# Two-layer hybrid backbone on eight cores: where the first norm of each layer is scaled and applied during the projections

## The chip, the cores and the metric

The kernel runs on the 8 cores of one Trainium2 chip. Each core works on its own 1536 tokens and needs nothing from the other cores. The metric is the device time in microseconds (us) of the slowest core, for one execution of the whole program.

Per core there are five instruction streams: TensorE (PE in the profile; its weight loads are PEld), VectorE (DVE), ScalarE (ACT), GpSimd (POOL) and SyncE (SP). They run independently and meet at semaphores.

## The reference

Two layers, each of which begins with a norm, a modulation and one combined projection; the change lies in this part:

```
h  = rmsnorm(x, norm1_g) * (1 + scale1) + shift1      # modulation: silu(c) @ w_ada + b_ada
z  = h @ w_in                                         # q, k, v, mLSTM, Fourier and gate columns
qa = rope(rmsnorm(q) * q_norm_g);  ka = rope(rmsnorm(k) * k_norm_g)   # rotary on latent tokens only
...                                                   # attention, mLSTM, Fourier, merge, output projection
x  = x + gate2 * ((silu(fg) * fv) @ w_ffn_out)        # SwiGLU FFN
```

A core has 512 context tokens (two sequences of 256) and 1024 latent tokens, a model width of 1024 and an FFN width of 2816.

## The kernel before, in words

**Tiling.** x lies transposed in SBUF as `xT`, [128 channels, token block, channel chunk k, 512 tokens]: 3 token blocks (`NT`) with 8 chunks each. The blocks are taken in the order `ORD = [1, 2, 0]`, so the position o = 0, 1, 2 means the two latent blocks and then the context block. The projections run over 12 tiles of 128 tokens, in the order `TORD`: tiles at positions 0 to 7 are latent, 8 to 11 are context.

**The norm.** `ni` counts the norms; 0 and 2 are the first norms of the two layers. For each chunk (o, k), VectorE multiplies x by the reciprocal root in `nrs` (`dve_scale`, L1818), and ScalarE applies scale and shift and writes bf16 into `hT` (`act_affine`, L1467), from which TensorE projects. Between the two lies a buffer that `scaled` picks: for (ni, o) = (0, 0) the eight tiles `nx`, otherwise the pair `ntmp`, used by k modulo 2. VectorE's count of scaled chunks is the semaphore `n_tm`, ScalarE's count of written chunks is `n_hT`; with two buffers, VectorE waits for `n_hT` before it reuses one.

**The start.** `dve_begin` copies the transposed x out of PSUM, scales the eight chunks of block 0 into `nx`, adds the biases to four slabs of the modulation (`dve_ada`, L1792, after TensorE's products at L946), derives `modd` (L1809), and applies four of the eight chunks of block 0 itself (L1783); ScalarE applies the other four. A memset of a column of `Vaug` (L1859) follows, on which GpSimd waits before it issues its next loads. TensorE's first projection (L983) waits for eight written chunks and for the loads of `wq` and `wkv`.

**The projection loop** (`pe_qkv`, `act_qkv`, `dve_qkv`, `pool_projections`), once for every tile n, in program order on each engine:

- TensorE: project tile n+1 into a pair of PSUM banks (L983, L985), a side product (L1079 or L1043), then the transposes of tile n-2 (L966, L969). A bank pair is used again once VectorE has divided the tile two before it (`q_md`).
- ScalarE: squares of tile n (L1485, L1486), a copy of v (L1487), the root (L1493), then the affine steps listed for n, then copies of a side product and of transposed tiles.
- VectorE: sums of the squares (L1833), the gains of tile n-1 (L1856, L1857), the division of tile n (L1840, L1846, L1848), then the scalings listed for n. Two rows of gate preactivations (L1890, L1892) come once in four tiles.
- GpSimd: rotary embedding of tile n (L824 to L829, six tensor_tensor) once its gains are done, and a plain cast (L816) for the context tiles; after the last one it issues the next weight loads.

`NORM_AT[l]` lists which chunks (o, k) are scaled, and applied, at tile n of layer l. In layer 0 blocks 1 and 2 are done there (16 chunks, in tiles 0 to 5), in layer 1 only block 2 (8 chunks, in tiles 0 to 3), because blocks 0 and 1 were done beside the FFN before it. After the loop comes the attention of the layer, whose scores (L1125) wait for every tile; in layer 0 ten more slabs of modulation weights are loaded beside it into one buffer.

Of the kernel before, what the change touches and what calls it, by code (L numbers as in the profile page):

```python
# [6 lines left out]
F32 = mybir.dt.float32  # L7
# [76 lines left out]
for si, (s0, Ts, is_s) in enumerate(SEQS):  # L84
    n = Ts // 128
# [25 lines left out]
def _side(l, kind, args, bank):  # L111
# [8 lines left out]
ADA_IDX = {w: n for n, w in enumerate([(0, s) for s in range(4)] + ADA_F)}  # L120


NORM_AT = [{n: [(1 + n // 3, k) for k in ((0, 1, 2), (3, 4, 5), (6, 7))[n % 3]] for n in range(6)},
           {n: [(2, 2 * n), (2, 2 * n + 1)] for n in range(4)}]
NORM_BESIDE = {8 * o + 10 + n: [(o, 2 * n), (o, 2 * n + 1)] for o in range(2) for n in range(4)}


# [194 lines left out]
class Kernel:  # L322
# [10 lines left out]
    def at(self, name, off, shape, dt):  # L333

        return self.nc.alloc_sbuf_tensor_at(name, list(shape), dt, offset=self.base + off)
# [41 lines left out]
    def memory(self, st):  # L377
        self.base, end = ARENA
        at = self.at
        o = 0  # L380
# [25 lines left out]
        Y = X + 49152  # L406
# [17 lines left out]
            self.nrs.append([at("nrs%d_%d" % (s, i), n0 + 6144 + 2048 * i, [128, 512], F32) for i in range(2)])  # L424
        self.nrs[0].append(at("nrs0_2", Y + 78848, [128, 512], F32))
        self.nx = [at("nx%d" % k, Y + 49152 + 2048 * k, [128, 512], F32) for k in range(8)]

        self.qT = at("qT", Y, [128, 4, T], BF16)
        self.kT2 = at("kT2", Y + 12288, [128, 4, T + 256], BF16)
# [1027 lines left out]
        act.activation(out=rs[:], in_=rs[:], func=AF.Exp, scale=-0.5).then_inc(self.n_rt, 1)  # L1457

    def scaled(self, ni, o, k):
        return self.nx[k] if (ni, o) == (0, 0) else self.ntmp[ni % 2][k % 2]  # L1460

    def act_affine(self, act, ni, o, k):
        l, nt = ni // 2, block_of(ni, o)
# [6 lines left out]
    def act_qkv(self, act, l):  # L1470
        eps = self.pv[:, PV_EPS:PV_EPS + 1]
        if l == 0:
            act.wait_ge(self.modd_set, 2)
            for k in range(0, 8, 2):
                self.act_affine(act, 0, 0, k)
        act.wait_ge(self.q_on, l + 1)

        def first(n):
            m, t = 12 * l + n, TORD[n]
            i2 = n % 2  # L1480
            bq, bkv = self.banks[2 * i2], self.banks[2 * i2 + 1]
            act.wait_ge(self.q_ps, m + 1)
            if n >= 2:
                act.wait_ge(self.q_ss, m - 1)
            act.activation(out=self.sqqk[i2][:, 0:512], in_=bq[:], func=AF.Square)  # L1485
            act.activation(out=self.sqqk[i2][:, 512:768], in_=bkv[:, 0:256], func=AF.Square).then_inc(self.q_sq, 1)  # L1486
            act.copy(out=self.Vaug[:, t if t < 4 else t + 2, :, 0:64], in_=bkv[:, 256:512].rearrange("p (h d) -> p h d", d=64))  # L1487
            if t < 4:
                if 4 * l + t >= 2:
                    act.wait_ge(self.d_ov[i2], 16 * (2 * l + t // 2))  # L1490
                act.copy(out=self.vst[i2][:], in_=bkv[:, 256:512]).then_inc(self.q_vst, 1)
            act.wait_ge(self.q_ss, m + 1)
            act.activation(out=self.ssq[i2][:], in_=self.ssq[i2][:], func=AF.Sqrt, scale=1.0 / 64, bias=eps).then_inc(self.q_rt, 1)  # L1493
# [12 lines left out]

        for n in range(TILES):
            first(n)
            for o, k in NORM_AT[l].get(n, []):
                self.act_affine(act, 2 * l, o, k)  # L1510
            if n == 1:
                turned(0)
                turned(1)
            if n >= 1:
                for it in P_SIDE[l][n - 1]:
                    if it.kind == "u":
                        self.act_side(act, l, "u", it)
            if n >= 3:
                turned(n - 1)
        for n in range(TILES - 1, TILES + 2):  # L1520
            turned(n)
# [245 lines left out]
    def dve_begin(self, dve):  # L1767
        dve.memset(self.onesb[:], 1.0)
        for n, t in enumerate(TORD):
            dve.wait_ge(self.x_tr, 2 * n + 2)  # L1770
            dve.tensor_copy(out=self.xT[:, t // 4, 4:8, (t % 4) * 128:(t % 4 + 1) * 128],
                            in_=self.banks[(2 * n + 1) % 4][:].rearrange("p (a b) -> p a b", b=128)).then_inc(self.x_dve, 1)
            if n in (9, 11):
                for k in range(4 * (n // 10), 4 * (n // 10) + 4):
                    self.dve_scale(dve, 0, 0, k)
        dve.wait_ge(self.d_pv, 16)
        for s in range(4):
            self.dve_ada(dve, 0, s, self.banks[7][:, 0:8], self.ada_ps, ADA_IDX[0, s] + 1, self.ada_ev)
# [33 lines left out]
    def dve_scale(self, dve, ni, o, k):  # L1812
        i = 24 * ni + o * 8 + k
        if k == 0:
            dve.wait_ge(self.n_rt, 3 * ni + o + 1)
        if i >= 10:
            dve.wait_ge(self.n_hT, i - 1)
        dve.tensor_tensor(out=self.scaled(ni, o, k)[:], in0=self.xc(k, block_of(ni, o)), in1=self.nrs_of(ni, o)[:],  # L1818
                          op=ALU.mult).then_inc(self.n_tm, 1)
# [524 lines left out]
```

## Time and profile before

| | us |
|---|---|
| median of 3 runs | 1919.81 |
| the profiled execution | 1914.06 |
| its span, slowest core (core 5) | 1912.5 |
| the spans of the 8 cores | 1902.4 to 1912.5 |
| busy: PE, DVE, ACT, POOL | 1691.5, 696.0, 724.5, 412.7 |

The span runs from the first to the last instruction of a core; the 1.6 us between it and the execution's own time lie around it. Busy times of the engines overlap. All rows further down are of core 5 unless they say otherwise, with times from the start of its span.

### The profile page before, as it was taken

To read this page: it belongs to the slowest core of one execution; us is meant where nothing else is said; L and a number is where in the kernel's file an instruction comes from. 1 tells how busy PE (TensorE), PEld (TensorE's weight loads), DVE (VectorE), ACT (ScalarE), POOL (GpSimd) and SP (SyncE) were. 2 spreads that over 40 slices of the span, in tenths; PEclk is the share of its full clock that TensorE was granted. 3 is DMA by queue.
4 is the path that set the end of the run, shared out by engine and by line. 5 is a ranking of instruction groups with operands and counts; after the bars stand their busy time and mean duration, and the time that the engine had idled before them with its cause. 6 is when DMAs were issued, how large, how long until landed. Compare 5 with 4: busy or idle time off the path is not lost.

```text
span 1912.5 us, 29550 instructions; the slowest of 8 cores (1902.4 to 1912.5 us)
## 1 busy us (share of the span) xinstructions
PE 1691.5 (88%) x10584; PEld 790.9 (41%) x10584; DVE 696.0 (36%) x1119; ACT 724.5 (38%) x1156; POOL 412.7 (22%) x443
## 2 busy tenths in 40 slices
PE   5578877878989899999998876798999999999999
PEld 3233333334444344444443333343444434444454
DVE  2364662114553522111134746522554451222111
ACT  4356554533342711111233575675234361111111
POOL 1263000003745001111002700000664401000100
PEclk8788988989999999999999989999899999999999
DMA  9935217678345529977535053134626536533711
GB/s 221 114 133 91 30 17 130 124 126 221 59 93 126 68 34 125 115 99 83 91 71 98 15 78 45 24 80 119 172 46 176 67 45 70 71 45 31 88 51 55
DMA packets 196956, 169.58 MB, mean 89 GB/s; under 512 B 57984, under 2 KB 184320, under 8 KB 194256
## 3 DMA queue, kind: packets, MB, share of 16 engines
q0 software_dynamic: 153072, 95.59, 38.9%
q1 hardware_dynamic: 43744, 72.11, 11.9%
q8 instruction: 89, 1.46, 0.3%
q14 instruction: 51, 0.42, 0.1%
HBM read 229.08 MB, written 34.19 MB: 138 GB/s over the span
## 4 chain that ended last, share of the span: by engine, by line
PE 72%; DVE 8%; DMA 7%; issue 5%; ACT 5%; POOL 3%; another core or an unknown queue 1%; SPq 0%; DVEq 0%; ACTq 0%; POOLq 0%
PE bank L1361 24%; PE bank L1389 12%; PE bank L1053 8%; DMA wb<-w_ada 4%; PE bank L1334 4%; PE bank L1303 4%; PE bank L1063 3%; PE bank L1071 2%; PE bank L1125 2%; PE bank L1139 2%; PE bank L1079 2%; DVE ntmp L1818 1%; PE bank L1295 1%; PE bank L946 1%; PE bank L940 1%
## 5 line engine op out<-in xcount | busy, mean ns | idle before, releaser
L1361 PE MATMUL bank<-hT,wb 128*128 128x512 bf16 x2112 | 461.2, 381 | 6.4 <-DVE hid L2203 6.4
L1361 PEld LDWEIGHTS bank<-hT,wb 128*128 128x128 bf16 x2112 | 206.5, 98 | 256.4 <-issue 12.1
L1389 PE MATMUL bank<-hid,f2w 128*128 128x512 bf16 x1056 | 235.4, 379 | 1.0 <-DVE modT L1792 1.0
L2203 DVE TENSOR_TENSOR hid<-bank,fsl 128x512 bf16<-128x512 f32 x132 | 91.1, 692 | 364.8 <-ACT fsl L1734 364.8
L1530 ACT ACTIVATE PT<-bank 128x1024 bf16<-128x1024 f32 x176 | 179.5, 1025 | 113.7 <-PE bank L1125 112.1
L1734 ACT ACTIVATE fsl<-bank 128x512 bf16<-128x512 f32 x132 | 78.7, 598 | 371.9 <-PE bank L1361 371.0
L1053 PE MATMUL bank<-hT,wb 128*128 128x512 bf16 x768 | 202.8, 402 | 10.9 <-DVE gab L1950 6.3
L1389 PEld LDWEIGHTS bank<-hid,f2w 128*128 128x128 bf16 x1056 | 103.3, 98 | 120.5 <-issue 1.0
L1442 ACT ACTIVATE nsq<-xT 128x512 bf16<-128x512 f32 x96 | 59.3, 628 | 142.3 <-DVE xT L2214 90.9
L1053 PEld LDWEIGHTS bank<-hT,wb 128*128 128x128 bf16 x768 | 71.8, 102 | 98.3 <-issue 36.0
L2214 DVE SCALAR_TENSOR_TENSOR xT<-bank,modT,xT 128x512 f32<-128x512 f32 x48 | 36.1, 751 | 196.5 <-PE bank L1389 196.5
L755 POOL DMA_DIRECT2D wb<-w_f x44 | 38.7, 888 | 311.0 <-PE bank L1361 266.1
L1334 PE MATMUL bank<-merged,wb 128*128 128x512 bf16 x384 | 90.0, 379 | 3.2 <-DVE prm L2182 3.2
L983 PE MATMUL bank<-wb,hT 128*128 128x512 bf16 x192 | 53.7, 430 | 42.5 <-DVE qkn L1848 21.5
L1303 PE MATMUL bank<-hT,wb 128*128 128x512 bf16 x384 | 89.7, 379 | 0.0
L1467 ACT ACTIVATE hT<-ntmp,modT,modd 128x512 bf16<-128x512 f32 x88 | 69.6, 812 | 45.6 <-DVE ntmp L1818 45.6
L1079 PE MATMUL bank<-hT,wb 128*128 128x512 bf16 x288 | 74.7, 398 | 9.1 <-DVE cvp L1985 9.1
L1125 PE MATMUL bank<-qT,kT 64*128 64x512 bf16 (+1 forms) x384 | 73.3, 395 | 7.5 <-ACT PT L1530 4.4
L705 POOL DMA_DIRECT2D wb<-w_in x22 | 19.7, 904 | 270.6 <-PE bank L1099 113.6
L1818 DVE TENSOR_TENSOR ntmp<-xT,nrs 128x512 f32<-128x512 f32 x88 | 70.7, 826 | 20.0 <-ACT nrs L1457 16.6
L1139 PE MATMUL bank<-Vaug,PT 128*128 128x65 bf16 x1408 | 76.9, 200 | 0.0
L1139 PEld LDWEIGHTS bank<-Vaug,PT 128*128 128x128 bf16 x1408 | 58.6, 101 | 43.9 <-issue 38.3
(206 smaller groups left out, 2126.3 us busy)
## 6 DMA issues: line engine op xcount, KB each, us to landing
wb<-w_f POOLq DMA_DIRECT2D x44, 512.0 KB, 9.5
wb<-w_in POOLq DMA_DIRECT2D x20, 1024.0 KB, 15.3
wb<-w_ada POOLq DMA_DIRECT2D x20, 1024.0 KB, 11.9
xs<-xT SPq DMA_DIRECT2D x6, 2048.0 KB, 6.4
fsc<-gfb SPq DMA_DIRECT2D x48, 256.0 KB, 4.5
part<-fsc SPq DMA_DIRECT2D x8, 1536.0 KB, 12.7
xT<-xs SPq DMA_DIRECT2D x6, 2048.0 KB, 17.0
f2w<-w_f POOLq DMA_DIRECT2D x16, 704.0 KB, 17.8
```

The costliest lines, as they stand in the source:

```text
L1053: mm = pe.matmul(bank[:], lhsT=wv[:, k, (j % 4) * 128:(j % 4 + 1) * 128], rhs=self.hT[:, nt, k, :], start=(k == 0), stop=(k == 7))
L1079: mm = pe.matmul(bank[:], lhsT=wv[:, k, c * 128:(c + 1) * 128], rhs=self.hT[:, nt, k, :], start=(k == 0), stop=(k == 7))
L1125: mm = pe.matmul(banks[2 * (u % 2) + e][:, c * LB:(c + 1) * LB], lhsT=self.kT2[e * 64:e * 64 + 64, g, k0:k0 + 128], rhs=self.qT[e * 64:e * ...
L1139: mm = pe.matmul(banks[4 + e][:, lt * 65:(lt + 1) * 65], lhsT=self.PT[u % 4][:, e, c * LB + lt * 128:c * LB + (lt + 1) * 128], rhs=self.Va ...
L1303: mm = pe.matmul(bank[:], lhsT=gv[:, k, (j % 4) * 128:(j % 4 + 1) * 128], rhs=self.hT[:, nt, k, :], start=(k == 0), stop=(k == 7))
L1334: mm = pe.matmul(banks[g % 6][:], lhsT=wov[:, k, (j % 4) * 128:(j % 4 + 1) * 128], rhs=self.merged[:, PARTS.index((k, nt)), 0, :], start=( ...
L1361: mm = pe.matmul(banks[(2 * i + gv) % 6][:], lhsT=wv[:, k, c0:c0 + 128], rhs=self.hT[:, nt, k, :], start=(k == 0), stop=(k == 7))
L1389: mm = pe.matmul(banks[FBANK[g % 5]][:], lhsT=self.f2w[j][:, k, :], rhs=self.hid[:, k, nt * 512:(nt + 1) * 512], start=(k == 0), stop=(k = ...
L1530: act.activation(out=self.PT[u % 4][:].rearrange("p e x -> p (e x)"), in_=self.pairs[u % 2][:], func=AF.Exp, scale=0.125).then_inc(self.a_ ...
L1734: act.activation(out=self.fsl[i % 2][:], in_=self.banks[(2 * i) % 6][:], func=AF.Silu).then_inc(self.h_sl, 1)
L1818: dve.tensor_tensor(out=self.scaled(ni, o, k)[:], in0=self.xc(k, block_of(ni, o)), in1=self.nrs_of(ni, o)[:], op=ALU.mult).then_inc(self.n ...
L2203: dve.tensor_tensor(out=self.hid[:, j, nt * 512:(nt + 1) * 512], in0=self.banks[(2 * i + 1) % 6][:], in1=self.fsl[i % 2][:], op=ALU.mult). ...
```

## The change

Three things move, and nothing is added or removed: the number of instructions of each engine is the same, and each chunk is scaled once and applied once.

- In layer 0 the eight chunks of block 1 are scaled in `dve_begin`, behind those of block 0 and ahead of the modulation's slabs, into eight tiles of their own (`nx1`, over the memory that held the loaded x and that later holds q and k). ScalarE applies them at tiles 0, 1 and 2 (`NORM_HELD`).
- In layer 0 the chunks of block 2 are scaled two at a time at tiles 1 to 4, where it was up to three at tiles 3 to 5.
- In both layers ScalarE applies what `NORM_AT` lists one tile later than VectorE scales it.

```diff
--- before.py
+++ after.py
@@ -120,8 +120,8 @@
 ADA_IDX = {w: n for n, w in enumerate([(0, s) for s in range(4)] + ADA_F)}
 
 
-NORM_AT = [{n: [(1 + n // 3, k) for k in ((0, 1, 2), (3, 4, 5), (6, 7))[n % 3]] for n in range(6)},
-           {n: [(2, 2 * n), (2, 2 * n + 1)] for n in range(4)}]
+NORM_AT = [{n + 1: [(2, 2 * n), (2, 2 * n + 1)] for n in range(4)}, {n: [(2, 2 * n), (2, 2 * n + 1)] for n in range(4)}]
+NORM_HELD = {0: (6, 7, 0), 1: (1, 2, 3), 2: (4, 5)}
 NORM_BESIDE = {8 * o + 10 + n: [(o, 2 * n), (o, 2 * n + 1)] for o in range(2) for n in range(4)}
 
 
@@ -424,6 +424,8 @@
             self.nrs.append([at("nrs%d_%d" % (s, i), n0 + 6144 + 2048 * i, [128, 512], F32) for i in range(2)])
         self.nrs[0].append(at("nrs0_2", Y + 78848, [128, 512], F32))
         self.nx = [at("nx%d" % k, Y + 49152 + 2048 * k, [128, 512], F32) for k in range(8)]
+
+        self.nx1 = [at("nx1_%d" % k, Y + 2048 * k, [128, 512], F32) for k in range(8)]
 
         self.qT = at("qT", Y, [128, 4, T], BF16)
         self.kT2 = at("kT2", Y + 12288, [128, 4, T + 256], BF16)
@@ -1457,7 +1459,9 @@
         act.activation(out=rs[:], in_=rs[:], func=AF.Exp, scale=-0.5).then_inc(self.n_rt, 1)
 
     def scaled(self, ni, o, k):
-        return self.nx[k] if (ni, o) == (0, 0) else self.ntmp[ni % 2][k % 2]
+        if ni == 0 and o < 2:
+            return (self.nx, self.nx1)[o][k]
+        return self.ntmp[ni % 2][k % 2]
 
     def act_affine(self, act, ni, o, k):
         l, nt = ni // 2, block_of(ni, o)
@@ -1506,7 +1510,10 @@
 
         for n in range(TILES):
             first(n)
-            for o, k in NORM_AT[l].get(n, []):
+            if l == 0:
+                for k in NORM_HELD.get(n, ()):
+                    self.act_affine(act, 0, 1, k)
+            for o, k in NORM_AT[l].get(n - 1, []):
                 self.act_affine(act, 2 * l, o, k)
             if n == 1:
                 turned(0)
@@ -1773,6 +1780,8 @@
             if n in (9, 11):
                 for k in range(4 * (n // 10), 4 * (n // 10) + 4):
                     self.dve_scale(dve, 0, 0, k)
+        for k in range(8):
+            self.dve_scale(dve, 0, 1, k)
         dve.wait_ge(self.d_pv, 16)
         for s in range(4):
             self.dve_ada(dve, 0, s, self.banks[7][:, 0:8], self.ada_ps, ADA_IDX[0, s] + 1, self.ada_ev)
@@ -1813,7 +1822,7 @@
         i = 24 * ni + o * 8 + k
         if k == 0:
             dve.wait_ge(self.n_rt, 3 * ni + o + 1)
-        if i >= 10:
+        if i >= 18:
             dve.wait_ge(self.n_hT, i - 1)
         dve.tensor_tensor(out=self.scaled(ni, o, k)[:], in0=self.xc(k, block_of(ni, o)), in1=self.nrs_of(ni, o)[:],
                           op=ALU.mult).then_inc(self.n_tm, 1)
```

VectorE, at the start of layer 0, before: the scalings of block 0 (`nx`) end, and the slabs (`modT`) follow.

```order
L1818 TENSOR_TENSOR nx_88<-xT,nrs_0_73 128x512
L1818 TENSOR_TENSOR nx_89<-xT,nrs_0_73 128x512
L1792 TENSOR_TENSOR modT<-bank,pv 128x8 [waits d_pv,ada_ps]
L1792 TENSOR_TENSOR modT<-bank,pv 128x8 [waits ada_ps] x3
L1809 SCALAR_TENSOR_TENSOR modd<-modT,pv 128x8 [waits ada_ev]
L1809 SCALAR_TENSOR_TENSOR modd<-modT,pv 128x8
```

The same place in the changed kernel (first and last two of the eight new scalings):

```order
L1827 TENSOR_TENSOR nx_89<-xT,nrs_0_73 128x512
L1827 TENSOR_TENSOR nx_0_90<-xT,nrs_1_74 128x512 [waits n_rt]
L1827 TENSOR_TENSOR nx_1_91<-xT,nrs_1_74 128x512
...
L1827 TENSOR_TENSOR nx_6_96<-xT,nrs_1_74 128x512
L1827 TENSOR_TENSOR nx_7_97<-xT,nrs_1_74 128x512
L1801 TENSOR_TENSOR modT<-bank,pv 128x8 [waits d_pv,ada_ps]
L1801 TENSOR_TENSOR modT<-bank,pv 128x8 [waits ada_ps] x3
L1818 SCALAR_TENSOR_TENSOR modd<-modT,pv 128x8 [waits ada_ev]
```

The eight scalings now stand between the last one of block 0 and the first slab.

VectorE in layer 0, from the division of tile 0 to the scalings at tile 1, before:

```order
L1865 CAST wgb<-wg_raw 128x8x12 [waits g_ch,d_wg]
L1865 CAST wgb<-wg_raw 128x8x12 x3
L1818 TENSOR_TENSOR ntmp_0_71<-xT,nrs_1_74 128x512 [waits n_rt]
L1818 TENSOR_TENSOR ntmp_1_72<-xT,nrs_1_74 128x512
L1818 TENSOR_TENSOR ntmp_0_71<-xT,nrs_1_74 128x512 [waits n_hT]
L1833 TENSOR_REDUCE ssq_107<-sqqk_97 128x12 [waits q_sq]
L1856 TENSOR_TENSOR qkn_98<-qkn_98,pv 128x512 [waits q_md]
L1857 TENSOR_TENSOR qkn_98<-qkn_98,pv 128x256
L1840 RECIPROCAL ssq_107<-ssq_107 128x12 [waits q_rt]
L1846 TENSOR_TENSOR qkn_99<-bank,ssq_107 128x512 [waits q_rc]
L1848 TENSOR_TENSOR qkn_99<-bank,ssq_107 128x256
L1818 TENSOR_TENSOR ntmp_1_72<-xT,nrs_1_74 128x512 [waits n_hT]
```

The same place in the changed kernel:

```order
L1874 CAST wgb<-wg_raw 128x8x12 [waits g_ch,d_wg]
L1874 CAST wgb<-wg_raw 128x8x12 x3
L1842 TENSOR_REDUCE ssq_115<-sqqk_105 128x12 [waits q_sq]
L1865 TENSOR_TENSOR qkn_106<-qkn_106,pv 128x512 [waits q_md]
L1866 TENSOR_TENSOR qkn_106<-qkn_106,pv 128x256
L1849 RECIPROCAL ssq_115<-ssq_115 128x12 [waits q_rt]
L1855 TENSOR_TENSOR qkn_107<-bank,ssq_115 128x512 [waits q_rc]
L1857 TENSOR_TENSOR qkn_107<-bank,ssq_115 128x256
L1827 TENSOR_TENSOR ntmp_0_71<-xT,nrs_2_81 128x512 [waits n_rt]
L1827 TENSOR_TENSOR ntmp_1_72<-xT,nrs_2_81 128x512
```

The scalings that waited for ScalarE (`n_hT`) are gone from this place; two of block 2 stand there, with a wait for `n_rt` alone.

ScalarE in layer 1, tiles 0 and 1, before:

```order
L1493 ACTIVATE ssq_106<-ssq_106,pv 128x12 [waits q_ss]
L1467 ACTIVATE hT<-ntmp_0_71,modT,modd 128x512 [waits n_tm]
L1467 ACTIVATE hT<-ntmp_1_72,modT,modd 128x512 [waits n_tm]
L1485 ACTIVATE sqqk_97<-bank 128x512 [waits q_ps]
L1486 ACTIVATE sqqk_97<-bank 128x256
L1487 CAST Vaug<-bank 128x4x64
L1493 ACTIVATE ssq_107<-ssq_107,pv 128x12 [waits q_ss]
L1467 ACTIVATE hT<-ntmp_0_71,modT,modd 128x512 [waits n_tm]
L1467 ACTIVATE hT<-ntmp_1_72,modT,modd 128x512 [waits n_tm]
L1505 COPY kT_91<-bank 128x4x128 [waits q_tq] x2
```

The same place in the changed kernel:

```order
L1497 ACTIVATE ssq_114<-ssq_114,pv 128x12 [waits q_ss]
L1489 ACTIVATE sqqk_105<-bank 128x512 [waits q_ps]
L1490 ACTIVATE sqqk_105<-bank 128x256
L1491 CAST Vaug<-bank 128x4x64
L1497 ACTIVATE ssq_115<-ssq_115,pv 128x12 [waits q_ss]
L1471 ACTIVATE hT<-ntmp_0_71,modT,modd 128x512 [waits n_tm]
L1471 ACTIVATE hT<-ntmp_1_72,modT,modd 128x512 [waits n_tm]
L1509 COPY kT_99<-bank 128x4x128 [waits q_tq] x2
```

The affine steps of the chunks that VectorE scales at tile 0 now stand behind the root of tile 1.

## Rows read from the trace of the kernel before

**Rows 1.** The page, part 4: shares of the chain that ended last, by line.

```profile
PE bank L1361 24%; PE bank L1389 12%; PE bank L1053 8%; DMA wb<-w_ada 4%; PE bank L1334 4%; PE bank L1303 4%; PE bank L1063 3%; PE bank L1071 2%; PE bank L1125 2%; PE bank L1139 2%; PE bank L1079 2%; DVE ntmp L1818 1%; PE bank L1295 1%; PE bank L946 1%; PE bank L940 1%
```

**Rows 2.** Windows of core 5: busy us of each engine, granted clock, DMA share, GB/s.

```profile
0.00:71.00 71.00, 33.59 (x248) 22.88 (x248) 16.27 (x34) 29.88 (x49) 12.51 (x20) 0.75 1.07 198
71.00:169.00 98.00, 75.56 (x427) 33.89 (x429) 64.03 (x100) 47.58 (x101) 54.07 (x55) 0.88 0.36 97
169.00:470.00 301.00, 235.42 (x2011) 107.71 (x2008) 110.42 (x182) 156.13 (x222) 27.13 (x35) 0.87 0.59 106
...
1019.00:1103.00 84.00, 69.80 (x412) 32.03 (x412) 55.55 (x90) 40.63 (x92) 50.16 (x54) 0.94 0.13 38
```

**Rows 3.** Timeline, core 5, VectorE, start: start, us, engine, line, tiles, idle before.

```profile
45.35 2.49 DVE L1818 TENSOR_TENSOR nx<-xT,nrs 128x512 f32<-128x512 f32 x4
52.76 0.17 DVE L1792 TENSOR_TENSOR modT<-bank,pv 128x8 f32<-128x8 f32 x1 [4.92 <-PE bank L946]
...
59.92 0.10 DVE L1859 MEMSET Vaug<- 128x56 bf16 x1
```

**Rows 4.** Timeline, core 5, ScalarE, start.

```profile
51.76 0.63 ACT L1457 ACTIVATE nrs<-nrs 128x512 f32<-128x512 f32 x1
...
57.67 2.94 ACT L1467 ACTIVATE hT<-nx,modT,modd 128x512 bf16<-128x512 f32 x4 [3.98 <-DVE modd L1809]
```

**Rows 5.** Timeline, core 5, TensorE: first projection, and the fifth tile's.

```profile
71.12 3.57 PE L983 MATMUL bank<-wb,hT 128*128 128x512 bf16 x8 [14.23 <-DMA wb<-w_in]
...
104.67 3.57 PE L983 MATMUL bank<-wb,hT 128*128 128x512 bf16 x8 [6.67 <-ACT hT L1467]
```

**Rows 6.** Timeline, core 7, ScalarE, start.

```profile
58.61 2.93 ACT L1467 ACTIVATE hT<-nx,modT,modd 128x512 bf16<-128x512 f32 x4 [3.98 <-DVE modd L1809]
```

**Rows 7.** Timeline, core 7, TensorE: first projection.

```profile
69.47 3.44 PE L983 MATMUL bank<-wb,hT 128*128 128x512 bf16 x8 [11.64 <-DMA wb<-w_in]
```

**Rows 8.** Timeline, core 5, VectorE, first layer's tiles.

```profile
84.03 1.29 DVE L1818 TENSOR_TENSOR ntmp<-xT,nrs 128x512 f32<-128x512 f32 x2
...
88.19 0.95 DVE L1833 TENSOR_REDUCE ssq<-sqqk 128x12 f32<-128x768 f32 x1 [1.77 <-ACT sqqk L1486]
...
91.26 3.89 DVE L1818 TENSOR_TENSOR ntmp<-xT,nrs 128x512 f32<-128x512 f32 x3
97.88 0.95 DVE L1833 TENSOR_REDUCE ssq<-sqqk 128x12 f32<-128x768 f32 x1 [2.74 <-ACT sqqk L1486]
...
122.69 0.73 DVE L1890 TENSOR_SCALAR gi<-bank,pv 64x512 f32<-64x512 f32 x1
...
139.49 1.08 DVE L1857 TENSOR_TENSOR qkn<-qkn,pv 128x256 f32<-128x256 f32 x1
```

**Rows 9.** Timeline, core 5, ScalarE, third tile's step.

```profile
95.24 0.81 ACT L1467 ACTIVATE hT<-ntmp,modT,modd 128x512 bf16<-128x512 f32 x1 [0.46 <-DVE ntmp L1818]
...
96.90 0.61 ACT L1485 ACTIVATE sqqk<-bank 128x512 f32<-128x512 f32 x1
```

**Rows 10.** Timeline, core 5, GpSimd: rope starts of tiles; L816 follows the last.

```profile
90.23 0.86 POOL L824 TENSOR_TENSOR rta<-qkn,pv 128x384 f32<-128x384 f32 x1 [24.90 <-DVE qkn L1857]
...
127.66 0.86 POOL L824 TENSOR_TENSOR rta<-qkn,pv 128x384 f32<-128x384 f32 x1 [2.20 <-DVE qkn L1857]
...
142.65 0.86 POOL L824 TENSOR_TENSOR rta<-qkn,pv 128x384 f32<-128x384 f32 x1 [0.20 <-POOL qkr L829]
...
149.10 0.86 POOL L824 TENSOR_TENSOR rta<-qkn,pv 128x384 f32<-128x384 f32 x1 [0.20 <-POOL qkr L829]
...
155.14 0.82 POOL L816 CAST qkr<-qkn 128x768 bf16<-128x768 f32 x1
```

**Rows 11.** Timeline, core 5, VectorE, second layer, second tile.

```profile
1032.62 0.95 DVE L1833 TENSOR_REDUCE ssq<-sqqk 128x12 f32<-128x768 f32 x1 [1.87 <-ACT sqqk L1486]
```

**Rows 12.** Timeline, core 5, GpSimd, second layer: first rope, and after the last.

```profile
1034.65 0.86 POOL L824 TENSOR_TENSOR rta<-qkn,pv 128x384 f32<-128x384 f32 x1 [14.81 <-DVE qkn L1857]
...
1092.49 0.82 POOL L816 CAST qkr<-qkn 128x768 bf16<-128x768 f32 x1
```

## The prediction, made before the changed kernel was run

> **What bounds the kernel now.** I read the chain that ended last first [rows 1]. Its large shares are TensorE's lines in the FFN and the merge, which the change does not touch; of the touched part it shows the scaling (`ntmp`, L1818) with 1%, about 19 us, though that line's instructions are cheap. So the scaling sits on the path at some place. The windows by stage [rows 2] say which: in the projections of layer 0 (71 to 169 us) TensorE is busy 75.6 of 98 us and no other engine is over 64.0, in those of layer 1 (1019 to 1103) TensorE is busy 69.8 of 84. No engine is full; engines wait for each other in turn.
>
> The timelines show the turn. In layer 0 VectorE's sum of tile 1 starts at 88.19, its scalings at 91.26 (3.07 us of sums, gains and division), and the next sum at 97.88, after 2.74 us in which it waited for ScalarE's squares [rows 8]. ScalarE meanwhile applied the third chunk as soon as VectorE had scaled it (95.24), and only then came to two copies and the squares (96.90) [rows 9]. Scaling, affine, squares, sum: VectorE and ScalarE alternate, and a tile costs the sum of both. GpSimd's rope of a tile, which needs the gains, starts at 90.23 for tile 0, 127.66 for tile 4, and at 142.65 and 149.10 for tiles 6 and 7; the cast behind the last starts at 155.14 [rows 10]. The later ones are 6.45 apart and the last takes 6.04: there GpSimd is the limit, earlier a tile took (127.66 - 90.23) / 4 = 9.36. TensorE's transposes and the attention's scores follow the last ropes in a fixed order, so I take the end of the last rope as the end of this stage.
>
> **Part 1: the eight scalings at the start.** The reciprocal root of block 1 is ready at 51.76 + 0.63 = 52.39 [rows 4], and VectorE idled 4.92 us before the first slab's bias at 52.76 [rows 3]. Four scalings of block 0 took 2.49 just before [rows 3], 0.62 each; beside a rope three took 3.89 [rows 8], 1.3 each. So the bounds for eight are 5.0 and 10.4 us, and I take 5.0, since no rope runs here. They end at 57.4; the slabs, a handshake between TensorE and VectorE, move by 4.6 us, and with them `modd`, the eight applied chunks (ScalarE's last ends at 57.67 + 2.94 = 60.61 [rows 4], now 65.2) and the memset at 59.92 [rows 3], for which GpSimd's queue waits before it issues the loads of old values, `wvo` and constants. Those loads are wanted only in the attention.
>
> What hides this: TensorE's first projection starts at 71.12 after 14.23 us of waiting for weights [rows 5]. The cover is 10.5 us. Core 7 has the least: 58.61 + 2.93 = 61.54 [rows 6] against 69.47 [rows 7], 7.9 us; 4.6 leaves 3.3. Cost 0. At the upper bound the slabs would move by 10.0, and core 7 would lose 10.0 - 7.9 = 2.1 us.
>
> **Part 2: layer 0's tiles.** Step by step, with S(n) the start of the sum of tile n and R(n) the start of its rope. Tile 0 goes as before up to 84.03, where VectorE came to its first scaling [rows 8]; now the sum of tile 1 stands there. The squares that it needs are behind three affine steps of chunks scaled long ago, 0.82 each [rows 9] with no wait between them, and should be done by 84. S(1) = 84.2 (before 88.19), so R(0) = 90.23 - 4.0 = 86.2. At tile 1: 3.07 for sum, gains, division, then two scalings beside a rope, 2.6: S(2) = 89.9. ScalarE reaches its squares of tile 2 at about 89 (three affine steps, two copies), so it no longer decides.
> Tiles 2, 3 and 4: now the gains run beside a rope too. The 256-wide one takes 1.08 there [rows 8]; for the pair I add 1.0. A step is 3.07 + 1.0 + 2.6 = 6.7, and with two handshakes some 7.0. S(3) = 96.9, S(4) = 103.9, and tile 4 has the two gate rows after it, 0.73 + 0.76 = 1.5 [rows 8]: S(5) = 112.4. ScalarE's own step has nine instructions of at most 0.82 and mostly about 0.6 [rows 9], some 5 us, and a wait for the sum (0.95 [rows 8]): 6, hidden behind VectorE's 7.
> The rope of tile 4 needs its gains, which stand behind the sum of tile 5: R(4) = 112.4 + 0.95 + 1.5 = 114.9, against 127.66. By GpSimd alone, with 6.8 for a rope that meets four such instructions, it would be 86.2 + 4 x 6.8 = 113.4, so both are near the limit. From there no scaling is left and ropes run at 6.45: end = 114.9 + 3 x 6.45 + 6.04 = 140.3, against 155.14 [rows 10]. Gain 14.8.
> TensorE's 6.7 us of waiting for `hT` before the fifth tile's projection (104.67) [rows 5] go too: that projection can start after the division of tile 2, near 94. They are inside the 14.8, not added.
>
> **Part 3: layer 1's tiles.** Nothing is moved to an earlier stage; only the affine steps come later. VectorE idled 1.87 us before the sum of tile 1 at 1032.62, for squares that stood behind two affine steps [rows 11]; that goes, so S(1) = 1030.75 and R(0) = 1034.65 - 1.87 = 1032.8 [rows 12]. S(2) = 1030.75 + 3.07 + 2.6 = 1036.4, S(3) = 1043.4, S(4) = 1050.4. R(3), behind the gains, is 1050.4 + 0.95 + 2.0 = 1053.4; tile 4 scales nothing, so R(4) = R(3) + 6.8 = 1060.2, and end = 1060.2 + 3 x 6.45 + 6.04 = 1085.6, against 1092.49 [rows 12]. Gain 6.9.
>
> **The sum.** 14.8 + 6.9 - 0 = 21.7 us. Behind both stages everything is released by counts, not by a clock: the next weight loads are issued by GpSimd after its last cast, and the slabs (`wb<-w_ada`, 4% of the chain [rows 1]) wait for a buffer that the attention's own products free. So the attention moves as a whole. The profiled execution would go from 1914.06 to 1892.4. It was 0.3% under the median of the runs, 1919.81; against that median I predict 1919.8 - 21.7 = 1898.1.
>
> Bounds of the step. Below: if scalings cost GpSimd and VectorE nothing extra, ropes run at 6.45 from R(0); layer 0 ends at 86.2 + 7 x 6.45 + 6.04 = 137.4, layer 1 at 1032.8 + 51.2 = 1084.0: gain 17.7 + 8.5 = 26.2, time 1893.6. Above: the port rival below.
>
> **Rivals.**
> *Port.* VectorE's two gains and two scalings of a tile now all run beside a rope, where before the gains mostly came between ropes. If each waited for a whole operation of the rope (six in 6.45 us, so 1.0 each) the four would take 4 x 1.6 and the step 0.9 + 6.4 + 1.3 = 8.6 instead of 7.0. Three steps in layer 0 and two in layer 1: 5 x 1.6 = 8 us less gain: 13.7, time 1906. For it: three took 3.89 beside a rope, twice their time alone. Against: even there each waited 0.7, not 1.0.
> The Trainium skill, SBUF — State Buffer, "Who interferes with whom", says that a VectorE instruction with two SBUF inputs contends with a GpSimd one that reads SBUF, and that the one that comes second blocks fully. By that rule this rival's 1906 would stand if each came just after a rope operation's start; the 3.89 agrees with a block of part of an operation.
> *Given back.* The attention of layer 0 doesn't move because its loads end when they did: layer 0's 14.8 are lost and 6.9 stay, time 1913. Against: none of those loads is issued before the last rope.
> *Clock, in favour.* The attention of layer 0 (169 to 470) had a granted clock of 0.87 with TensorE busy 235.4 us [rows 2]; a smoother start at 0.92 would give another 235.4 x (1 - 0.87 / 0.92) = 12.8 us, time 1885.
> *Clock, against.* The same at work to the other side: where TensorE enters the attention after another pattern of waits and the clock of those 301 us falls to the 0.75 of the start, TensorE's work grows by 235.4 x (0.87 / 0.75 - 1) = 37.7, time 1936, slower than before. It decides from 235.4 x (0.87 / c - 1) = 21.7, so c = 0.80. Against: the projections had 0.88 and will wait less.
> *Cover.* The eight scalings take 10.4 us and the first projection slips by 2.1: time 1900.
> *No effect.* Squares wait for something else, such as TensorE's projection: time 1920. Against: the idle time that goes is put down to `ntmp` and `sqqk` in the rows, not to TensorE [rows 8, 9, 11].
>
> **How the numbers follow.** Main case 0.63; port 0.14; given back 0.05; clock in favour 0.08; clock against 0.03; cover 0.04; no effect 0.03. The time is the main case's, 1898. The range, 1887 to 1909, holds main, port, cover and a good part of the clock's gain, some 0.84, and takes in the bounds 1893.6 and 1906 with some 4 us for the difference between runs. 2% of 1920 is 38 us, about what a measurement of this kernel can tell from no change. No case but an unnamed one gives 38 us of gain, and the slower case gives 16: faster by over 2% 0.02, within 2% 0.97, slower by over 2% 0.01.
>
> **What the profile after would show.** Right: a first projection still at 70 to 71 us behind weights; sums of tile 1 near 84; no wait of VectorE for squares in tiles 1 to 4 and none of ScalarE for scalings; ropes at 6.5 to 7.1 us in tiles 0 to 4; last rope's end near 140 and first scores near 154; in layer 1 a stage 7 us shorter; the attention as long as before. Wrong: sums still behind squares, steps over 8 us in both layers, or an attention longer by what the projections gave.

## The result, and the profile after

Some executions of either kernel fall into a slower state, in which the cores of one die show a lower granted clock, and the times here leave them out. The changed kernel takes 1898.4 us (median; 1896.9 to 1900.1), the kernel before it 1919.8 (1919.5 to 1922.5): a ratio of 0.9885, 95% interval 0.9865 to 0.9904. The medians are 21.4 us apart, the ratio stands for 22.1, and its interval for 18 to 26; 21.7 were forecast. The profiled execution took 1900.05 us, and its slowest core is now core 6. The rows of before [rows 2 to 12] are of core 5, those of [rows 6, 7] of core 7, so a comparison goes by lengths of stages, not by clock times.

I cut every core's trace at the same events. The layer 0 stage is from the first projection matmul to the cast behind the last rope, the layer 1 stage likewise, the attention from its first scores to GpSimd's first multiplication of the block behind it (`kw`). In us, the mean of eight cores and the range:

| stage | before | after | difference |
|---|---|---|---|
| start, up to the first projection | 70.4 (69.5-71.4) | 70.4 (69.8-71.7) | 0 |
| layer 0 | 83.7 (83.1-84.9) | 69.4 (68.8-70.0) | -14.3 (forecast -14.8) |
| attention of layer 0 | 273.3 (267.6-277.6) | 273.6 (268.6-279.4) | +0.3 |
| layer 1 | 73.4 (73.3-73.6) | 66.8 (66.77-66.81) | -6.6 (forecast -6.9) |
| attention of layer 1 | 232.6 (232.1-233.1) | 230.6 (229.6-231.1) | -2.0 |
| the stages between and behind, both layers | 573.8 and 573.4 | 574.6 and 576.0 | +3.4 |
| a core's span | 1908.3 (1902.4-1912.5) | 1888.6 (1882.7-1898.5) | -19.7 |

Between last cast and first scores lie another 14 us that hardly change. The two slowest cores differ by less than the medians, 1912.5 - 1898.5 = 14.0. In each of these two single executions the slowest core is the one with the longest attention in layer 0, 277.6 us before and 279.4 after, and the one after also has some 577.7 in each untouched stage, at the upper end of what the cores show (571.7 to 577.7). The means over cores are the better measure of a stage.

The windows of core 6 of the changed kernel by stage (busy us of TensorE, its weight loads, VectorE, ScalarE, GpSimd; granted clock; DMA share; GB/s):

```profile
69.80:152.60 82.80, 69.13 (x424) 31.86 (x425) 61.26 (x92) 46.25 (x101) 55.26 (x57) 0.97 0.44 116
152.60:432.00 279.40, 212.06 (x1827) 96.63 (x1827) 97.14 (x156) 149.87 (x210) 14.58 (x18) 0.87 0.58 95
...
1009.70:1090.20 80.50, 68.72 (x426) 32.05 (x428) 60.83 (x92) 41.84 (x95) 53.96 (x57) 0.98 0.14 40
```

Against [rows 2]: TensorE's work in the projections reads 69.1 where it read 75.6, at a granted clock of 0.97 where it had 0.88. No engine is full here either: GpSimd has 55 of 83 us, VectorE 61.

VectorE, core 6, from the start to the fourth tile (start, us, engine, line, tiles, idle before); it answers [rows 3, 8]:

```profile
53.37 4.91 DVE L1827 TENSOR_TENSOR nx<-xT,nrs 128x512 f32<-128x512 f32 x8 [4.66 <-ACT nrs L1459]
...
82.11 0.95 DVE L1842 TENSOR_REDUCE ssq<-sqqk 128x12 f32<-128x768 f32 x1
82.98 0.68 DVE L1865 TENSOR_TENSOR qkn<-qkn,pv 128x512 f32<-128x512 f32 x1
83.58 0.42 DVE L1866 TENSOR_TENSOR qkn<-qkn,pv 128x256 f32<-128x256 f32 x1
...
85.18 2.61 DVE L1827 TENSOR_TENSOR ntmp<-xT,nrs 128x512 f32<-128x512 f32 x2
87.72 0.94 DVE L1842 TENSOR_REDUCE ssq<-sqqk 128x12 f32<-128x768 f32 x1
88.58 1.32 DVE L1865 TENSOR_TENSOR qkn<-qkn,pv 128x512 f32<-128x512 f32 x1
89.81 1.22 DVE L1866 TENSOR_TENSOR qkn<-qkn,pv 128x256 f32<-128x256 f32 x1
...
94.80 0.94 DVE L1842 TENSOR_REDUCE ssq<-sqqk 128x12 f32<-128x768 f32 x1
...
101.94 0.94 DVE L1842 TENSOR_REDUCE ssq<-sqqk 128x12 f32<-128x768 f32 x1
...
114.60 0.95 DVE L1842 TENSOR_REDUCE ssq<-sqqk 128x12 f32<-128x768 f32 x1 [0.33 <-ACT sqqk L1490]
```

The eight scalings take 4.91 us, at the lower bound. The sum of tile 1 (82.11, 12.3 us behind the first projection; before, on core 5, 17.1) and those of tiles 2 and 3 have no bracket: VectorE waits for squares only from tile 6 on (114.60), there 0.33 us. The two gains beside a rope take 1.32 and 1.22, where alone (82.98, 83.58) they take 0.68 and 0.42; two scalings take 2.61, 1.3 each. Sums are 94.80 - 87.72 = 7.1 us apart. In the kernel before, the sums of tiles 1 to 5 follow each other at 8.0 to 10.3 us.

ScalarE, core 6; it answers [rows 9]:

```profile
90.37 1.51 ACT L1471 ACTIVATE hT<-ntmp,modT,modd 128x512 bf16<-128x512 f32 x2
...
95.84 0.30 ACT L1497 ACTIVATE ssq<-ssq,pv 128x12 f32<-128x12 f32 x1 [2.48 <-DVE ssq L1842]
...
111.06 0.30 ACT L1497 ACTIVATE ssq<-ssq,pv 128x12 f32<-128x12 f32 x1 [4.38 <-DVE ssq L1842]
```

The two chunks applied at 90.37 are those scaled at 85.18, and follow without a wait. The idle time now stands before the root, 2.48 to 4.38 us: ScalarE is ahead and waits for VectorE's sum.

TensorE, core 6; it answers [rows 5]:

```profile
58.50 0.99 PE L948 MATMUL bank<-scT,adab 128*128 128x2 bf16 x32 [4.97 <-DVE modT L1801]
...
69.81 3.57 PE L985 MATMUL bank<-wb,hT 128*128 128x512 bf16 x8 [7.49 <-DMA wb<-w_in]
...
92.55 1.89 PE L985 MATMUL bank<-wb,hT 128*128 128x512 bf16 x8 [0.81 <-DVE qkn L1857]
...
152.61 1.04 PE L1127 MATMUL bank<-qT,kT 64*128 64x256 bf16 x8 [1.53 <-ACT kT L1509]
```

The slabs' step (58.50) now waits 4.97 for VectorE, and the first projection 7.49 for weights instead of 14.23: what the scalings took came out of that cover. The fifth tile's projection (92.55) waits 0.81, before 6.67. The first scores stand at 152.61, 153.5 in the mean of the cores (154 was forecast).

GpSimd, core 6: starts of ropes (of tiles 0 to 5), two later operations of the first rope, and the cast behind the last rope; it answers [rows 10]:

```profile
84.14 0.86 POOL L826 TENSOR_TENSOR rta<-qkn,pv 128x384 f32<-128x384 f32 x1 [13.15 <-DVE qkn L1866]
...
88.48 0.85 POOL L830 TENSOR_TENSOR rtb<-qkn,pv 128x384 f32<-128x384 f32 x1
89.48 1.27 POOL L831 TENSOR_TENSOR qkr<-rta,rtb 128x384 bf16<-128x384 f32 x1
91.23 0.87 POOL L826 TENSOR_TENSOR rta<-qkn,pv 128x384 f32<-128x384 f32 x1 [0.48 <-DVE qkn L1866]
...
98.38 0.87 POOL L826 TENSOR_TENSOR rta<-qkn,pv 128x384 f32<-128x384 f32 x1 [0.55 <-DVE qkn L1866]
...
105.87 0.87 POOL L826 TENSOR_TENSOR rta<-qkn,pv 128x384 f32<-128x384 f32 x1 [0.90 <-DVE qkn L1866]
...
113.21 0.87 POOL L826 TENSOR_TENSOR rta<-qkn,pv 128x384 f32<-128x384 f32 x1 [0.55 <-DVE qkn L1866]
...
119.67 0.86 POOL L826 TENSOR_TENSOR rta<-qkn,pv 128x384 f32<-128x384 f32 x1 [0.20 <-POOL qkr L831]
...
138.93 0.83 POOL L818 CAST qkr<-qkn 128x768 bf16<-128x768 f32 x1
```

The starts are 7.1 to 7.5 apart up to tile 4, each behind a gain that came 0.5 to 0.9 late (`<-DVE qkn`), then 6.5, behind GpSimd's own last operation. Here GpSimd and VectorE are both near their limit.

The two operations in the middle show what VectorE loses. The gain that starts at 88.58 ends at 88.58 + 1.32 = 89.90, 0.57 behind the end of the rope operation that was under way (88.48 + 0.85 = 89.33); the one that starts at 89.81 ends at 91.03, 0.28 behind the end of the next (89.48 + 1.27 = 90.75). This holds without exception in layer 0 of the changed kernel, on all eight cores: the 64 scalings and 56 wide gains that start during a rope operation end 0.55 to 0.61 us behind its end, the 64 narrow gains 0.28 to 0.29. So each waits for the rest of the operation that is under way and then runs. The sum (one input, 0.94 at 87.72) and the division (one input in PSUM, 0.69 at 91.27) run beside the rope at their usual length.

### The profile page after: what moved, and what is told of

It is laid out like the page before. It is cut to its first block, busy times and chain, and to the rows that moved or that the text cites. A ratio compares the mean times of both kernels' runs of the same rounds, so it can differ in the third digit from the quotient of the medians.

```text
span 1898.5 us, 29542 instructions; the slowest of 8 cores (1882.7 to 1898.5 us)
## 1 busy us (share of the span) xinstructions
PE 1694.6 (89%) x10584; PEld 793.3 (42%) x10584; DVE 701.9 (37%) x1119; ACT 721.9 (38%) x1156; POOL 413.6 (22%) x443
## 4 chain that ended last, share of the span: by engine, by line
PE 74%; DVE 7%; DMA 5%; issue 5%; ACT 4%; POOL 3%; another core or an unknown queue 0%; DVEq 0%; ACTq 0%; SPq 0%; POOLq 0%
PE bank L1363 24%; PE bank L1391 12%; PE bank L1055 8%; DMA wb<-w_ada 4%; PE bank L1305 4%; PE bank L1336 4%; PE bank L1065 3%; PE bank L1073 2%; PE bank L1127 2%; PE bank L1141 2%; PE bank L1081 2%; PE bank L1297 1%; PE bank L948 1%; DMA xtmp<-xin 1%; PE bank L942 1%
## 5 line engine op out<-in xcount | busy, mean ns | idle before, releaser
L1081 PE MATMUL bank<-hT,wb 128*128 128x512 bf16 x288 | 74.6, 398 | 9.2 <-DVE cvp L1994 9.1
L707 POOL DMA_DIRECT2D wb<-w_in x22 | 19.7, 904 | 271.3 <-PE bank L1101 113.5
L896 POOL TENSOR_TENSOR merged<-part,prm 128x512 bf16<-128x512 f32 x48 | 60.8, 1267 | 62.8 <-DVE prm L2191 61.6
L1073 PE MATMUL bank<-wb,hT 128*128 128x512 bf16 x192 | 54.4, 420 | 21.7 <-DVE cvs L1994 14.0
L707 POOL DMA_DIRECT2D wb<-w_ada x20 | 17.7, 886 | 244.6 <-PE bank L948 108.1
```

Source lines behind the costliest of these rows:

```text
L1073: mm = pe.matmul(bank[:], lhsT=self.hc(k, t), rhs=wv[:, k, :], start=(k == 0), stop=(k == 7))
L1081: mm = pe.matmul(bank[:], lhsT=wv[:, k, c * 128:(c + 1) * 128], rhs=self.hT[:, nt, k, :], start=(k == 0), stop=(k == 7))
```

## The experiments

Besides their times, each has its stages read as in the table.

### The lag alone, in layer 1

```diff
             first(n)
-            for o, k in NORM_AT[l].get(n, []):
+            for o, k in NORM_AT[l].get(n - l, []):
                 self.act_affine(act, 2 * l, o, k)
```
(in the kernel before)

> The kernel before with one edit: in layer 1 the affine steps come one tile later, layer 0 is untouched. I measure two stages, each from the first projection to the cast behind the last rope: before they take 83.1 to 84.9 us in layer 0 and 73.3 to 73.6 in layer 1, in the changed kernel 68.8 to 70.0 and 66.8. Theory (VectorE and ScalarE took turns, and the lag alone ends it in layer 1): layer 1's stage is 66.8, layer 0's stays near 83.7, the time falls by about 7 us to 1914. Rival (layer 1's stage got shorter because it began with another clock or other loads after the earlier part had changed): layer 1's stage stays over 72 and the time stays at 1920.

Measured: 1913.9 against 1920.0 of before on that chip, ratio 0.9964 (0.9943 to 0.9985). Layer 0's stage is 83.5 to 84.9, mean 84.2, so not shortened; layer 1's is 66.8 on every core, as in the changed kernel. Core 0 of this kernel, VectorE in layer 1; it answers [rows 11]:

```profile
1038.42 1.29 DVE L1818 TENSOR_TENSOR ntmp<-xT,nrs 128x512 f32<-128x512 f32 x2
1039.62 0.95 DVE L1833 TENSOR_REDUCE ssq<-sqqk 128x12 f32<-128x768 f32 x1
...
1045.22 0.94 DVE L1833 TENSOR_REDUCE ssq<-sqqk 128x12 f32<-128x768 f32 x1
```

The sum of tile 1 (1039.62) stands without a wait behind two scalings; before, it waited 1.87 us there. The next sum stands 5.6 us behind it. Layer 1's 6.6 us come with the lag alone.

### Scaling early, without the lag

```diff
-NORM_AT = [{n + 1: [(2, 2 * n), (2, 2 * n + 1)] for n in range(4)}, ...
+NORM_AT = [{n + 2: [(2, 2 * n), (2, 2 * n + 1)] for n in range(4)}, ...
...
-            for o, k in NORM_AT[l].get(n - 1, []):
+            for o, k in NORM_AT[l].get(n, []):
                 self.act_affine(act, 2 * l, o, k)
```
(in the changed kernel)

> The changed kernel with the lag undone in both layers: block 1 of layer 0 is still scaled at the start, ScalarE's order in layer 0 is that of the changed kernel, but VectorE scales the chunks of block 2 at the same tile at which ScalarE applies them (tiles 2 to 5); layer 1 is as before. Theory (taking turns costs about 1.5 us in each of the four tiles that scale): layer 0's stage is about 73.5, layer 1's 73.4, time about 1910. Rival A (the early scaling is all of layer 0's gain): 69.4. Rival B (the lag is nearly all of it): over 79.

Measured: 1906.2, ratio 0.9933 (0.9906 to 0.9959). Layer 0's stage is 73.6 to 74.6, mean 73.9; layer 1's is 72.9 to 73.2, near the 73.4 of before. Core 1, VectorE, tiles 2 to 4:

```profile
93.69 2.66 DVE L1827 TENSOR_TENSOR ntmp<-xT,nrs 128x512 f32<-128x512 f32 x2
98.61 0.95 DVE L1842 TENSOR_REDUCE ssq<-sqqk 128x12 f32<-128x768 f32 x1 [2.26 <-ACT sqqk L1490]
...
107.64 0.95 DVE L1842 TENSOR_REDUCE ssq<-sqqk 128x12 f32<-128x768 f32 x1 [3.23 <-ACT sqqk L1490]
```

ScalarE, same core, same timeline:

```profile
95.04 0.81 ACT L1471 ACTIVATE hT<-ntmp,modT,modd 128x512 bf16<-128x512 f32 x1 [2.88 <-DVE ntmp L1827]
...
103.09 0.81 ACT L1471 ACTIVATE hT<-ntmp,modT,modd 128x512 bf16<-128x512 f32 x1 [3.13 <-DVE ntmp L1827]
```

The turn of [rows 8, 9] is back: ScalarE waits 2.88 and 3.13 for a scaling, and the next sum 2.26 and 3.23 for squares. So of layer 0's 14.3 us, 83.7 - 73.9 = 9.8 are there with early scaling alone, and the lag adds 73.9 - 69.4 = 4.5. The separation is not quite clean: to undo the lag while ScalarE's order stays, the pairs of block 2 were scaled a tile later, so tile 1 has no scaling here and tile 5 has a pair.

### Where the eight scalings stand

```diff
-        for k in range(8):
-            self.dve_scale(dve, 0, 1, k)
         dve.wait_ge(self.d_pv, 16)
...
         dve.memset(self.Vaug[:, :, :, 64:65], 1.0).then_inc(self.q_on, 1)
+        if l == 0:
+            for k in range(8):
+                self.dve_scale(dve, 0, 1, k)
```

> The changed kernel with the eight scalings of block 1 put behind the memset of Vaug instead of ahead of the slabs, so that the slabs, modd and GpSimd's next loads are as early as before. Theory (the 4.6 us by which the slabs were moved lie under the wait for weights): the first projection still starts at 69.5 to 71.7 and layer 0's stage is 69 to 70. Rival (the moved loads or slabs cost something): the first projection starts over 1 us earlier or the stage is over 1 us shorter.

Measured, one execution: 1893.1. The first projection starts at 69.1 to 71.6, mean 70.3, against 70.4; the layer 0 stage is 68.5 to 69.9. Core 6, VectorE, start:

```profile
52.63 0.17 DVE L1799 TENSOR_TENSOR modT<-bank,pv 128x8 f32<-128x8 f32 x1 [4.93 <-PE bank L948]
...
60.23 0.10 DVE L1866 MEMSET Vaug<- 128x56 bf16 x1
60.77 4.30 DVE L1825 TENSOR_TENSOR nx<-xT,nrs 128x512 f32<-128x512 f32 x7
```

TensorE, same core, same timeline:

```profile
70.63 3.19 PE L985 MATMUL bank<-wb,hT 128*128 128x512 bf16 x7 [13.41 <-DMA wb<-w_in]
```

The slabs are back at 52.6 and TensorE's wait for weights back at 13.4 us, and the projection starts no earlier. Ahead of the slabs or behind them, the eight scalings cost nothing at the first projection or in the stage behind it. That this one execution is 5.3 us under the median of the changed kernel can't be told from the spread of single executions.

### The cover used up

The eight scalings are done twice ahead of the slabs, first into spare tiles that nothing reads.

```diff
+        dve.wait_ge(self.n_rt, 2)
+        dve.wait_ge(self.n_tm, 8)
+        for k in range(8):
+            dve.tensor_tensor(out=self.nx2[k][:], in0=self.xc(k, block_of(0, 1)), in1=self.nrs_of(0, 1)[:], op=ALU.mult)
         for k in range(8):
             self.dve_scale(dve, 0, 1, k)
         dve.wait_ge(self.d_pv, 16)
```

> The changed kernel with the eight scalings of block 1 done twice (first into spare tiles that nobody reads), ahead of the slabs. Theory (the cover has an edge): the slabs move by another 5 us, ScalarE's last chunk of block 0 ends near 71, and the first projection starts at 71 to 72.5 on every core, released by hT and no more by weights, 1 us later than in the changed kernel on the mean; the stage of layer 0 stays 69 to 70. Rival (the projection is held by something else, such as a load behind GpSimd's queue): it moves by the full 5 us, to 75, or not at all.

Measured, one execution: 1898.7. The first projection starts at 70.9 to 72.8, mean 71.6, 1.2 later than in the changed kernel; in the profiled executions of the other kernels here that mean is 70.2 to 71.0. Core 7, ScalarE, start; this and the next fence answer [rows 6, 7]:

```profile
67.87 2.93 ACT L1473 ACTIVATE hT<-nx,modT,modd 128x512 bf16<-128x512 f32 x4 [13.41 <-DVE modd L1824]
```

TensorE, same core, same timeline:

```profile
70.94 3.57 PE L987 MATMUL bank<-wb,hT 128*128 128x512 bf16 x8 [3.85 <-ACT hT L1473]
```

ScalarE's four chunks end at 67.87 + 2.93 = 70.80, 9.3 us later than before the change, and the projection starts behind them at 70.94, where it stood at 69.47 [rows 7]: 9.3 less the cover of 7.9 is 1.4, and 1.5 is measured. That the two agree to a tenth is luck: in the executions with the weights last, core 7's first projection starts anywhere from 69.1 to 71.8. What decides is the wait. On six of the eight cores `hT` is now the last to come; on cores 0 and 5 it is still the weights (`wb<-w_in`, waits of 5.0 and 4.4 us). So the cover has an edge, as the prediction said, and 9.3 us are just beyond it. That every core would wait for `hT` was wrong.

### The rope taken out

GpSimd casts all tiles plainly and rotates none; queries and keys of the latent tiles stay unrotated, so this shows only where the time is.

```diff
-            if t < 4:
+            if t < 12:
                 pool.tensor_copy(out=qr[:], in_=qn[:]).then_inc(self.q_rr, 1)
                 continue
```

> The changed kernel without the rotary embedding: GpSimd makes a plain cast of every tile, 0.83 us instead of 6.0 to 6.9, so q and k of latent tiles are left unrotated. Theory (GpSimd, with VectorE beside it, is what now limits the tiles): layer 0's stage falls from 69.4 to about 60, where TensorE's 5.9 us of work for a tile are next, layer 1's from 66.8 to about 58, and gains and scalings take their time alone (0.6 each). Rival (ScalarE and VectorE still limit each other): the stages stay within 3 us of 69.4 and 66.8.

Measured, one execution: 1878.7. From the first projection to the first scores layer 0 takes 71.7 to 73.0 us, mean 72.3, and 83.1 with ropes; layer 1 takes 71.0 or 71.1, and 80.5 with ropes. The cast of the ninth tile, at which the stages of the table end, comes 55.9 to 57.1 us behind the first projection in layer 0 and 55.2 in layer 1. About 60 and 58 were expected, so both stages shrank by some 3 us more. Core 1, VectorE, tiles 1 and 2:

```profile
85.09 1.28 DVE L1827 TENSOR_TENSOR ntmp<-xT,nrs 128x512 f32<-128x512 f32 x2
87.31 0.95 DVE L1842 TENSOR_REDUCE ssq<-sqqk 128x12 f32<-128x768 f32 x1 [0.94 <-ACT sqqk L1490]
88.18 0.68 DVE L1865 TENSOR_TENSOR qkn<-qkn,pv 128x512 f32<-128x512 f32 x1
88.78 0.42 DVE L1866 TENSOR_TENSOR qkn<-qkn,pv 128x256 f32<-128x256 f32 x1
```

TensorE, same core, same timeline:

```profile
85.62 1.89 PE L985 MATMUL bank<-wb,hT 128*128 128x512 bf16 x8
...
91.47 1.90 PE L985 MATMUL bank<-wb,hT 128*128 128x512 bf16 x8
...
96.66 0.39 PE L968 MATMUL bank<-identb,qkr 128*128 128x128 bf16 x4
96.97 0.41 PE L971 MATMUL bank<-identb,qkr 128*64 128x128 bf16 x8
97.32 1.90 PE L985 MATMUL bank<-wb,hT 128*128 128x512 bf16 x8
```

Two scalings take 1.28 us, not 2.61, and the gains 0.68 and 0.42, not 1.32 and 1.22: the same instructions in the same order, with no rope beside them. TensorE's tiles come 5.85 apart, and from 83.9 to 103 it has no idle time at all. So what the changed kernel spends above that, 7.1 us in tiles 1 to 4 and 6.5 in the later ones, is GpSimd's rope and what VectorE loses beside it, and TensorE is the next limit.

### Block 2 scaled ahead too, in both layers

This edit goes at what is left, the scalings beside the ropes: none stands in the loop's tiles 1 to 4 any more. Five chunks of block 2 come behind the memset of `Vaug`, three behind the first sum, into six spare tiles and the two of `ntmp`.

```diff
...
         dve.memset(self.Vaug[:, :, :, 64:65], 1.0).then_inc(self.q_on, 1)
+        for k in range(5):
+            self.dve_scale(dve, 2 * l, 2, k)
...
             sums(n)
+            if n == 0:
+                for k in range(5, 8):
+                    self.dve_scale(dve, 2 * l, 2, k)
...
-            for o, k in NORM_AT[l].get(n, []):
-                self.dve_scale(dve, 2 * l, o, k)
```

> The changed kernel, and in both layers block 2 is scaled ahead of the tiles too: five chunks behind the memset of Vaug, three behind the sum of tile 0, where VectorE waits for the root; they go to six spare tiles and the two of ntmp, so no tile of the loop scales anything. The affine steps stay where they are. Theory (behind the turns that went, a rope that meets two gains and two scalings takes 7.1 instead of the 6.45 that it takes with the gains alone, and VectorE's step is as long): layer 0's stage falls from 69.4 to about 65.6, layer 1's from 66.8 to 63.7, the time to about 1891, 7 us under the changed kernel. Rival (TensorE or ScalarE is as near the limit as VectorE): layer 0's stage stays over 68 and layer 1's over 66.

And the changed kernel again, on the same chip:

> The changed kernel itself, once more, on the same chip as the run with all scalings ahead: stages 69.4 and 66.8, time 1898, ratio to the kernel before 0.9885. Any theory gives the same.

Measured: 1887.0 against 1917.1 of before, ratio 0.9849 (0.9827 to 0.9870); the changed kernel there 1895.0, ratio 0.9889 (0.9871 to 0.9906). It is faster than both: its slowest time, 1889.4, is 5 us under the changed kernel's fastest. The layer 0 stage is 65.2 to 67.1, mean 65.9, layer 1's 63.7; the changed kernel has 68.9 (69.4 in its first profile) and 66.8. Core 5, VectorE, the scalings behind the memset and the sums of tiles 2 and 3:

```profile
65.69 3.10 DVE L1834 TENSOR_TENSOR nx<-xT,nrs 128x512 f32<-128x512 f32 x5 [0.69 <-ACT hT L1475]
...
86.40 0.95 DVE L1849 TENSOR_REDUCE ssq<-sqqk 128x12 f32<-128x768 f32 x1 [2.13 <-ACT sqqk L1494]
...
91.90 0.95 DVE L1849 TENSOR_REDUCE ssq<-sqqk 128x12 f32<-128x768 f32 x1 [1.13 <-ACT sqqk L1494]
```

GpSimd, same core, same timeline:

```profile
83.16 0.87 POOL L828 TENSOR_TENSOR rta<-qkn,pv 128x384 f32<-128x384 f32 x1 [12.87 <-DVE qkn L1873]
...
89.72 0.87 POOL L828 TENSOR_TENSOR rta<-qkn,pv 128x384 f32<-128x384 f32 x1 [0.49 <-DVE qkn L1873]
...
96.19 0.87 POOL L828 TENSOR_TENSOR rta<-qkn,pv 128x384 f32<-128x384 f32 x1 [0.20 <-POOL qkr L833]
...
102.55 0.86 POOL L828 TENSOR_TENSOR rta<-qkn,pv 128x384 f32<-128x384 f32 x1 [0.20 <-POOL qkr L833]
```

Ropes are 6.4 to 6.6 apart from the first on, released by GpSimd's own last operation from the third on. VectorE now has time left, 2.13 and 1.13 us before sums, in which it waits for ScalarE's squares; from the third rope on GpSimd's ropes wait for GpSimd alone.

## Why the prediction was right, and where its terms were off

- *What bounds the stage* held: VectorE and ScalarE alternated. The second experiment restores the turn and 4.5 us of layer 0, the first takes it out of layer 1 alone and gives that layer's full 6.6 us. The *no effect* rival is out by both.
- *Part 1*: 4.91 us where 5.0 was taken, slabs later, start unchanged (70.4 in the mean of both). The third experiment gives the slabs their place back and gains nothing at the first projection; the fourth, with as much again, delays it by 1.2 us. The *cover* rival had the right mechanism, but needed 10.4 us of scalings.
- *Part 2*: the step came out at 7.1 against 7.0, by terms that erred both ways. For the pair of gains I took 1.0 on top of 0.94 from the row of one; the pair takes 1.32 + 1.22 = 2.5, less their overlap 2.4, so that term was 0.4 too small; the 0.3 allowed for handshakes is not there, VectorE has no wait at its sums in tiles 2 and 3. That the step came out to a tenth is luck. The same holds for the ends: the first rope came 14.3 us behind the first projection where 86.2 - 71.1 = 15.1 was forecast, and the rope of tile 4 came 113.21 - 110.02 = 3.2 behind the sum of tile 5 where 2.5 was taken. The end of the stage was to be 140.3 - 71.1 = 69.2 behind the first projection, and is 69.4.
- The gain of layer 0 is 14.3, not 14.8: core 5's stage before was 155.14 - 71.12 = 84.0, 0.3 above the mean over cores. A forecast from one core's rows carries that core's spread.
- *Part 3*: the first rope was to come 1.87 us earlier, with steps of 7.0. The stage is 6.6 us shorter, not 6.9; the step is 7.1 there too (1037.65 - 1030.51 between rope starts on core 6), not 7.0.
- *Port*: the rival's mechanism is there, its size is too large. Beside a rope the four instructions lost 0.6 to 0.8 us each (the scalings in the mean of two), as the three of before did [rows 8], and not 1.0: they wait for the rest of the rope operation under way, not for a whole one (the gains at 88.58 and 89.81 above). Had it held, steps would be 8.6. Two scalings take 1.28 us once the ropes are gone. By the Trainium skill's SBUF — State Buffer, "Who interferes with whom", the second comer blocks fully. The trace agrees: each of these instructions ended 0.28 or 0.55 to 0.61 us behind the end of the rope operation under way.
- *Given back* is out: the attention of layer 0 moved as a whole, +0.3 us on the mean (+1.5 in the changed kernel's second profiled execution). What the two stages gave, 20.9 us, arrived at the end: the mean span fell by 19.7, with -2.0 in layer 1's attention and +3.4 in stages that the change doesn't touch. In the changed kernel's second profiled execution those stages are at 574.9 and 573.9, +1.6 in all, so about half of that +3.4 did not come again. Layer 1's attention was shorter than before by 1.0 us in the kernel with the lag alone, by 1.6 to 2.5 in the others with ropes, and by 0.1 without the ropes, though the change doesn't touch it; why stays open.
- *Clock*: neither case came. The attention of layer 0 kept its 0.87. The projections rose to 0.97, which no case had; the ends of the stages came where GpSimd's and VectorE's steps put them, so nothing of it is seen in the time. The attention's 0.87 is core 6's; over the cores it is 0.86 to 0.90 both before and after.

## What to carry to other kernels

When two engines work on one stream in turn, read where each one's idle time stands before you count their work. If the consumer's step of tile n is placed before another step on which the producer's next tile waits, one tile of lag takes both waits away. In layer 1 the same pair of buffers was enough, and four tiles gave 6.6 us. Then ask who is next (here GpSimd, with VectorE's two-input instructions waiting for its operations), and move work that needs no tile into idle time ahead of the loop; that was worth another 8 us in the last experiment.

## What was not expected of the hardware

- VectorE instructions with both inputs in SBUF got longer beside GpSimd's rope: 0.62 to 1.3 (scalings, 512 wide), 0.68 to 1.32 and 0.42 to 1.22 (gains, 512 and 256 wide). The short one nearly tripled. What each lost, 0.68, 0.64 and 0.80 us, is the rest of the rope operation that it met, so a shorter instruction lost no less. With the scalings moved away from the ropes, in the last experiment, rope starts are 6.4 to 6.6 us apart and no longer 7.1.
- GpSimd pays too, but less: a rope to the next takes 6.46 with two gains beside it; in the step of four such instructions it waits 0.5 to 0.9 for its input and takes 6.6 for itself (91.23 - 84.14 - 0.48).
- The granted clock of TensorE read 0.88 in layer 0's projections before and 0.97 after, where its waits are shorter, and 0.94 and 0.98 in layer 1's. Eight projection matmuls took 3.57 us after the long wait at the start, and before the change again after 6.67 us of waiting (104.67 [rows 5]); the fifth tile's took 1.89 after a wait of 0.81 (92.55).
- The attention of layer 0 differs by 8 to 17 us between the cores of one execution, in each kernel here. It is longer where TensorE waits longer for the loads of modulation slabs (`wb<-w_ada`): in the changed kernel 17.6 us of such waits on core 5, with the shortest attention (268.6), and 25.2 on core 6, with the longest (279.4). Why the loads come later on some cores stays open. The spread makes one execution's slowest core a poor measure of a change of 20 us.
